# Retention's chunk loop, one chunk deeper: inner products ahead of the output, masks first, gates two chunks late, scaled rows in place

### What does this kernel compute?

```python
def retention_chunk(S, q, k, v, log_g):
    ...
    inner = jnp.einsum('bihd,bjhd->bhij', q, k) * decay[None]
    cross_decay = jnp.exp((i + 1.0)[:, None] * log_g[None, :])
    o = (jnp.einsum('bhij,bjhe->bihe', inner, v)
         + jnp.einsum('bihd,bhde->bihe', q, S) * cross_decay[None, :, :, None])
    k_decay = jnp.exp((C - 1.0 - i)[:, None] * log_g[None, :])
    S_new = (S * jnp.exp(C * log_g)[None, :, None, None]
             + jnp.einsum('bjhd,bjhe,jh->bhde', k, v, k_decay))
    return S_new, o
...
    mu = jnp.mean(ro, axis=-1, keepdims=True)
    var = jnp.mean(jnp.square(ro - mu), axis=-1, keepdims=True)
    ro = (ro - mu) * lax.rsqrt(var + GN_EPS) * g_ret.astype(jnp.float32)[None, None]
    ro = ro.reshape(B, T, RET_WIDTH) * jax.nn.silu(rg.astype(jnp.float32))
```

### What was edited?

It touches the retention stage alone. TensorE forms the inner products of chunk t+1 ahead of the output of chunk t; the transposes of chunk t+2 and the update of the state for chunk t+1 come behind that output. VectorE takes the masks of a chunk first, then the centring of the chunk before it, the state, the variance of the chunk before, and the gate of the chunk two back. The centred rows have two buffers in place of one, GpSimd scales them where they are, and the tile `on` is gone. ScalarE's list is the same but for the buffer that the square reads.

```diff
--- before.py
+++ after.py
@@ -611,7 +611,7 @@
         inT = sb("inT", [128, 2, NPAIR, 128])
         S = sb("S", [128, 2, NPAIR, 128])
         kd = sb("kd", [NS, NH, HD])
-        oc, sq, on = (sb(n, [128, NH, HD]) for n in ("oc", "sq", "on"))
+        oc, sq = sb("oc", [128, 2, NH, HD]), sb("sq", [128, NH, HD])
         stat, mhalf = sb("stat2", [128, TT, 5, NH]), sb("mhalf2", [128, NH])
         mixr, S_out, S_last = kept_on
         S_in = sb("S_in", [128, DEC_B, NPAIR, 128])
@@ -691,9 +691,7 @@
                     pool.wait_ge(var_ready, t + 1)
                     pool.tensor_tensor(stat[0:rows, t, 4, :], stat[0:rows, t, 3, :], mhalf[0:rows, :], ALU.pow).then_inc(rstd_ready, 1)
                     pool.wait_ge(rstd_ready, t + 1)
-                    if t:
-                        pool.wait_ge(mix_ready, t)
-                    pool.tensor_tensor(on[0:rows], oc[0:rows], spread(stat[0:rows, t, 4, :], [rows, NH, HD]),
+                    pool.tensor_tensor(oc[0:rows, t % 2], oc[0:rows, t % 2], spread(stat[0:rows, t, 4, :], [rows, NH, HD]),
                                        ALU.mult).then_inc(on_ready, 1)
 
                 for t in range(PT):
@@ -721,7 +719,7 @@
                     act.wait_ge(oc_ready, t + 1)
                     if t:
                         act.wait_ge(square_sum_ready, t)
-                    act.activation(sq[0:rows], oc[0:rows], ACT.Square).then_inc(sq_ready, 1)
+                    act.activation(sq[0:rows], oc[0:rows, t % 2], ACT.Square).then_inc(sq_ready, 1)
 
                 evacuate(0)
                 for t in range(PT):
@@ -775,9 +773,9 @@
                     dve.wait_ge(sum_ready, t + 1)
                     dve.tensor_scalar(stat[0:rows, t, 1, :], stat[0:rows, t, 0, :], -1.0 / HD, None, ALU.mult).then_inc(mean_ready, 1)
                     dve.wait_ge(mean_ready, t + 1)
-                    if t:
-                        dve.wait_ge(on_ready, t)
-                    dve.tensor_tensor(oc[0:rows], o_ps[t % 2][0:rows], spread(stat[0:rows, t, 1, :], [rows, NH, HD]),
+                    if t >= 2:
+                        dve.wait_ge(mix_ready, t - 1)
+                    dve.tensor_tensor(oc[0:rows, t % 2], o_ps[t % 2][0:rows], spread(stat[0:rows, t, 1, :], [rows, NH, HD]),
                                       ALU.add).then_inc(oc_ready, 1)
 
                 def variance(t):
@@ -792,25 +790,29 @@
                     dve.wait_ge(on_ready, t + 1)
                     if t >= 2:
                         dve.wait_ge(mix_stored[t % 2], 16 * (t // 2))
-                    dve.tensor_tensor(mixr[0:rows, t % 2, :], on[0:rows].rearrange("p h d -> p (h d)"), head(t, 3, 0, NH),
+                    dve.tensor_tensor(mixr[0:rows, t % 2, :], oc[0:rows, t % 2].rearrange("p h d -> p (h d)"), head(t, 3, 0, NH),
                                       ALU.mult).then_inc(mix_ready, 1)
 
                 tables.clear(dve)
                 dve.wait_ge(cleared, 2)
                 for t in range(PT):
                     scores(t)
+                    if t:
+                        centre(t - 1)
                     if t + 1 < PT:
                         carry(t + 1)
                     if t == 2:
                         tables.build_rows(dve)
                     if t:
                         variance(t - 1)
-                        finish(t - 1)
-                    centre(t)
-                last_state()
+                    if t >= 2:
+                        finish(t - 2)
                 scores(SAMPLE)
                 sample_queries()
+                centre(PT - 1)
+                last_state()
                 variance(PT - 1)
+                finish(PT - 2)
                 one_sequence(dve, slice(0, DEC_B // 2 + 1))
                 finish(PT - 1)
                 tables.build_samples(dve, 0)
@@ -878,12 +880,16 @@
                     mm.then_inc(o_done, 1)
 
                 turn(0)
+                inner(0)
+                turn(1)
+                update(0)
                 for t in range(PT):
-                    inner(t)
-                    update(t)
-                    turn(t + 1)
+                    inner(t + 1)
                     output(t)
-                inner(SAMPLE)
+                    if t + 2 < TT:
+                        turn(t + 2)
+                    if t + 1 < PT:
+                        update(t + 1)
                 tables.sample_products(pe, 0)
                 pe.wait_ge(state_landed, 32)
                 pe.wait_ge(qd_ready, 1)
```

### What did one profiled run look like?

One profiled execution on the slowest core, in us unless ns is written; L12 is line 12 of the kernel. 1 busy time (PEld: TensorE's weight loads), 2 busy tenths in 40 slices (PEclk: granted clock), 3 DMA queues, 4 the chain that ended last, 5 costly groups with the idle time before them and its releaser, 6 DMA issues.

```text
span 1696.9 us, 23363 instructions
## 1 busy us (share of the span) xinstructions
PE 1582.2 (93%) x9366; PEld 1370.1 (81%) x9366; DVE 609.9 (36%) x977; ACT 405.3 (24%) x720; POOL 383.6 (23%) x459
## 2 busy tenths in 40 slices
PE   7999999988878876878999999999999999999994
PEld 6788888878645555767889999999999999999983
DVE  2233110106656653433552332333323233332355
ACT  4300121111134543433332211111211121111121
POOL 3255300012322223002554211111111111111111
PEclk9999999997879998998999999999999999999997
DMA  6323344129161109963435644535455353553345
GB/s 210 118 74 118 129 125 153 46 80 309 54 206 51 51 24 386 392 251 99 138 94 180 168 132 141 155 104 167 119 151 155 104 166 116 153 148 115 129 113 164
DMA packets 120272, 245.29 MB, mean 145 GB/s; under 512 B 20652, under 2 KB 82364, under 8 KB 115045
## 3 DMA queue, kind: packets, MB, share of 16 engines
q1 hardware_dynamic: 111400, 157.15, 29.2%
q0 software_dynamic: 6976, 71.32, 13.8%
q10 hardware_dynamic: 1824, 15.83, 2.2%
HBM read 214.08 MB, written 106.21 MB: 189 GB/s over the span
## 4 chain that ended last, share of the span: by engine, by line
PE 52%; DVE 1%; DMA 1%; issue 0%; POOL 0%; ACT 0%; DVEq 0%; POOLq 0%
PE y_ps L2125 30%; PE x_ps L2139 7%; PE y_ps L1729 6%; PE m_ps L2139 4%; PE d_ps L2139 4%; DMA own<-x_mid_scratch 1%; PE x_ps L1776 0%; DVE acc L2056 0%; DVE acc L2060 0%; PE m_ps L1723 0%; POOL stat L1935 0%; DVE acc L2044 0%; DVE m_lo L1675 0%; ACT m_hi L1636 0%; PE y_ps L2180 0%
## 5 line engine op out<-in xcount | busy, mean ns | idle before, releaser
L2125 PE MATMUL y_ps<-h_hi,gu_hi 128*128 128x384 f32 (+1 forms) x1056 | 345.9, 328 | 0.0
L2125 PE MATMUL y_ps<-h_hi,gu_lo 128*128 128x384 f32 (+1 forms) x1056 | 345.5, 327 | 0.0
L2125 PE MATMUL y_ps<-h_lo,gu_hi 128*128 128x384 f32 (+1 forms) x1056 | 345.5, 327 | 0.0
L2125 PEld LDWEIGHTS y_ps<-h_lo,gu_hi 128*128 128x128 f32 x1056 | 198.2, 188 | 2.0
L2125 PEld LDWEIGHTS y_ps<-h_hi,gu_hi 128*128 128x128 f32 x1056 | 198.2, 188 | 2.0
L2125 PEld LDWEIGHTS y_ps<-h_hi,gu_lo 128*128 128x128 f32 x1056 | 198.2, 188 | 0.0
L1903 POOL TENSOR_TENSOR f<-silu,f 128x384 fp32r<-128x384 f32 (+1 forms) x66 | 60.4, 915 | 604.9 <-ACT f L1965 417.5
L478 PE MATMUL z_ps<-w_hi,h_hi 128*128 128x512 f32 x488 | 191.2, 392 | 4.3 <-POOL h_lo L331 4.3
L478 PE MATMUL z_ps<-w_hi,h_lo 128*128 128x512 f32 x488 | 190.6, 391 | 0.0
L478 PE MATMUL z_ps<-w_lo,h_hi 128*128 128x512 f32 x488 | 190.5, 390 | 0.0
L2036 DVE TENSOR_TENSOR silu<-silu,y_ps 128x384 f32<-128x384 f32 (+1 forms) x66 | 35.1, 532 | 363.5 <-ACT silu L1962 358.0
(11 more groups left out here) (236 smaller groups left out, 2238.7 us busy)
## 6 DMA issues: line engine op xcount, KB each, us to landing
ks_sample<-cache_k_win POOLq DMA_DIRECT2D x60, 544.0 KB, 6.0
vs_sample<-cache_v_win POOLq DMA_DIRECT2D x60, 544.0 KB, 7.4
raw<-w_gu SPq DMA_DIRECT2D x84, 256.0 KB, 6.6
K<-cache_k_win SPq DMA_DIRECT2D x8, 2048.0 KB
w_raw<-w_in SPq DMA_DIRECT2D x14, 1024.0 KB
z_scratch<-z_out SPq DMA_DIRECT2D x56, 256.0 KB, 2.0
raw<-w_down SPq DMA_DIRECT2D x22, 512.0 KB, 5.2
zr<-z_scratch SPq DMA_DIRECT2D x8, 1024.0 KB, 10.4
```

What stands on the lines that cost most here:

```text
L2125: mm = pe.matmul(bank[u % 2][:, 0:n], w[s][:, k, h, :], x[:, k, c:c + n], start=(k, m) == (0, 0), stop=(k, m) == (KT - 1, 2))
```

### How long did it take before?

| | us |
|---|---|
| time, median of 3 (lowest, highest) | 1703.12 (1701.37, 1704.12) |
| the profiled execution's own time | 1698.48 |
| its span | 1696.9 |
| PE, PEld, DVE busy | 1582.2, 1370.1, 609.9 |
| ACT, POOL busy | 405.3, 383.6 |

### What happened to the run time?

Change in run time: +0.69%.

| | before | after |
|---|---|---|
| time, median of 9 (lowest, highest), us | 1703.12 (1700.71, 1704.12) | 1714.93 (1707.08, 1718.92) |
| ratio to before | | 1.0069, 95% interval 1.0056 to 1.0082 |
| the profiled execution's own time, and its span, us | 1698.48, 1696.9 | 1713.15, 1711.6 |

The account below looks back on a forecast made before the run. A chain through VectorE, ScalarE and TensorE was taken to bound retention: seven periods at 10.0 instead of 8.9 us, +8, less 1 for the sample rows, about +7 us. Predicted 1710.5 us, range 1702.5 to 1717.

Parts of the forecast that it names:

- Its own sum: Retention stage: seven periods at 10.0 instead of 8.9 us, +8 us, less 1 us given back, about +7 us.
- the ring: Retention loop: masks, centring, square, copies, 4.5 us, then inner products 1.1 and output 2.8; 8.4 us at full clock.
- the wait of VectorE for GpSimd: Ahead of each gating in retention, for scaled rows: 22.8 us over eight gatings; the change removes it from the loop.
- TensorE's idle time: About 2.4 us a chunk in retention; chunks in turns at full and low clock, 8.4 and 11.7 us, mean near 10.
- The one stretch at 0.50: Stretch of the trace before, TensorE at 1.2 GHz; at that level inner products and output take 7 to 8 us.
- VectorE's loop of before and the new one: Retention's seven periods: 10.0 us each instead of 8.9, +8 us in sum.
- the sample rows' inner products: End of retention: now ahead of the last output, they give back 1 us.
- the loss passes on whole: Behind retention: all of about +7 us is passed on, since the next stage begins when this one ends.
- The strongest counter-case: Retention: clock stays full, period 8.4 us or less, the last chunks' collision goes; the kernel takes 1700 us.
- the 10.6 us period of the last chunks: End of the retention loop before: a collision, taken to go in the case where the kernel takes 1700 us.
- TensorE's own list: TensorE's work for one retention chunk: some 6.1 us at full clock.

### Why was the prediction right, and where it missed?

The forecast was slower, 1710.5 us with a range of 1702.5 to 1717; measured were 1714.93 against 1703.12. Its own sum, +7 us on 1703.12, gives 1710.1 and not 1710.5.

The main cause of the outcome: with the inner products a chunk ahead, TensorE needs transposed rows that ScalarE, whose list was left alone, copies only behind the square of the chunk whose output has just ended. So masks, centring, square and copies lie in series between two outputs, and inner products and output close the ring. A period, from one start of VectorE's mask products to the next, was 8.6 us with inner products and output at full clock and 10.1 to 11.5 where they ran at the low one. Before, the mean granted clock over the seven chunks was 0.79 as well, but VectorE's list set the period, and the low clock showed only in a wait of 1.1 us at the last output. With TensorE's order alone put back, and everything else of the change kept, the kernel took 1679.42 us, ratio to before 0.9867. With the change whole and only ScalarE's copies moved ahead of its square it took 1677.85 us, ratio 0.9873.

- That the wait of VectorE for GpSimd would leave the loop and stop mattering: right. It had been 22.8 us over eight gatings. Put back into the changed kernel it was 20.2 us over seven chunks, and the kernel took 1714.5 us, ratio to before 1.0091 (1.0065 to 1.0118) beside 1.0069 (1.0056 to 1.0082).
- That the ring takes 4.5 us from the end of an output to the inner products, and 8.4 in all at full clock: right. The trace after has 4.6 (the output's last products end at 415.44, the inner products start at 420.05) and periods of 8.58 and 8.60. With the centring ahead of the masks the period fell to 7.3, so the masks were in it.
- That TensorE's idle time brings the granted clock down and chunks alternate between 8.4 and 11.7 us, 10.0 in the mean: right in the mean, and in the turns for four chunks only. The seven periods were 8.6, 11.5, 8.6, 11.1, 10.2, 10.2 and 10.1, mean 10.03, with the clock at 0.72 to 0.83 in all but the first; in the third the slow stretch fell on transposes and update, which have room. TensorE idled 2.83 us a turn at full clock, where 2.4 were forecast. Inner products and output took 6.5 to 6.9 us in the two slowest, not the 7 to 8 of the forecast, and that this and the fewer turns cancelled in the mean is luck. The one stretch at 0.50 that the forecast took its clock from was no idle one: TensorE was busy for all of its 9.00 us, and had idled 2.15 us ahead of it. With all seven at 8.6 the chunks would have taken 60.2 us, about 1.5 less than the 61.7 of before; the low clock makes 10.0 us of the 70.2. Filling the wait with useless products held the clock at 1.00 and brought the time back to 1699.37, beside 1700.11 for the kernel before on the same chip. A wait alone does not settle the clock, though: behind 2.83 us idle ahead of the inner products at 420.05 the granted clock was 0.57 (420.1 to 426.6), and behind the same 2.83 us ahead of those at 391.39 it was 1.00 (391.4 to 395.2). The Trainium skill, TensorE: Matmul & The Clock Gate, section What's actually happening, says that the gate passes a share of the pulses by how busy TensorE has been recently. The kernel with filler, busy throughout at 1.00, and the stretch at 0.57 agree with it.
- That VectorE's loop of before and the new one differ by +8 us over seven chunks: measured 8.5 (61.7 and 70.2).
- That the sample rows' inner products, moved ahead of the last output, give back 1 us: this step failed. The rest of the stage took 31.2 us in place of 29.8, 1.4 more. The samples' inner products did leave it, 1.1 us, but what stayed ran at a granted clock of 0.77 in place of 0.84: the distance products behind the last output took 5.43 us against 4.76 before, and the first 16 products with the samples' state 3.54 against 1.96, 2.2 us more together. In the kernel with filler, where the clock was full until then, they took 2.80 and 1.96, and the same rest 27.0. A slow clock in the loop is paid again behind it.
- That the loss passes on whole: right for what retention lost. The attention starts 10.0 us later, and the other 1.8 us of the 11.8 at the medians were not traced to a place. The profiled executions differ there by 4.7 us, 2.5 of it in the prompt's attention (167.2 and 169.7 us). The kernel with the gate put one chunk late has the same ring and took 167.2 us there, the one with filler 169.9, so those 2.5 us are not tied to the ring. What makes them was not tried and stays open.

The strongest counter-case was a clock that stays full, periods of 8.4 us or less and a time of 1700 us. The kernel with filler had the clock and the time, 1699.37, but periods of 9.26. The other part of that case, that the 10.6 us period of the last chunks goes, came true and is in the 70.2 us: that period was VectorE's gate taking 3.22 us and not 0.69. What the prediction had too large was TensorE's own list, 6.1 us a chunk: with TensorE's order back the period was 5.7, and the trace before has 5.80 from one chunk's inner products to the next (386.70 to 392.50).

The Trainium skill, Perfetto Trace Analysis, section Optimization Strategy, says that the same gap repeating on the engine that should be saturated can mean too few buffers. Here the same 2.83 us gap repeated in the chunks at full clock, and no buffer was missing: moving two copies ahead of the square in ScalarE's list took the gap to 0.27 us.

### What carries over to other kernels?

When one engine's work is moved a step ahead, its inputs must be produced a step ahead too: walk through the list of every engine that feeds it and ask what stands in front of that instruction and what that one waits for. An unchanged list can close a ring. Then compare the ring's length, not the engines' busy times, with the old period, and count idle time of TensorE in each turn as a risk for its granted clock, in the loop and in what follows. A low clock that cost 1.1 us while TensorE was off the critical path (0.79 in the mean over the chunks) cost 10.0 with the same mean once TensorE's work stood in the ring.

### What did the runs show of the hardware that was not expected?

- More work made the kernel faster: 26 us of useless products on TensorE, seven of 3.7 us, took the kernel from a ratio of 1.0069 to one of 0.9995.
- A GpSimd operation on 128x8 elements took 2.02 us in the changed kernel while VectorE's gate (0.69 us, two inputs in SBUF) ran at its start, and 1.64 to 1.66 with no such operation beside it; beside a VectorE product of 2.81 us it took 4.14 before. In the other direction VectorE's gate took 3.22 us before while GpSimd was at a product of 2.74 us, 1.51 beside one of 1.03, and 0.69 otherwise. The Trainium skill, SBUF — State Buffer, section SBUF: two separate sides, says that the two engines share a port pair that one of them, VectorE with two inputs in SBUF for instance, holds for a whole instruction while the other is blocked; these numbers agree with that. None of them was on the ring after the change; before it, the 3.22 us made a period of 10.6 us out of one of 8.1.
- A small VectorE operation with one input in SBUF was held up too. With the centring ahead of the masks one on 128x8 elements took 2.45 us in place of 0.17 beside GpSimd's product of 2.74, and since it stood in the ring that period was 9.6 us in place of 7.3.
